# A token block's own tiles arrive feature-major, their squares are summed by TensorE, and each half of a block waits for its own weights

**Trace summary.** One profiled execution on the slowest core, in us unless ns is written; L12 is line 12 of the kernel. 1 busy time (PEld: TensorE's weight loads), 2 busy tenths in 40 slices (PEclk: granted clock), 3 DMA queues, 4 the chain that ended last, 5 costly groups with the idle time before them and its releaser, 6 DMA issues.

```text
span 394.9 us, 6051 instructions; the slowest of 8 cores (393.4 to 394.9 us)
## 1 busy us (share of the span) xinstructions
PE 369.8 (94%) x2230; PEld 301.3 (76%) x2230; DVE 208.9 (53%) x465; ACT 178.2 (45%) x368; POOL 89.4 (23%) x84
## 2 busy tenths in 40 slices
PE   0869999999999999999999999996998999999995
PEld 0646777888888888888888888885786888788884
DVE  2342333784666613788325864255587667511654
ACT  3653535761554421625437523164586676601400
POOL 3200000432222101062350800007345455000000
PEclk9989999999999999999999999999799999999999
DMA  7998856248878645764449064141456874510322
GB/s 211 319 289 279 235 140 182 72 171 187 171 151 179 104 134 156 240 192 152 167 137 294 27 169 137 28 125 49 150 174 178 249 211 125 171 44 2 107 108 106
DMA packets 40642, 62.41 MB, mean 158 GB/s; under 512 B 17604, under 2 KB 22212, under 8 KB 39588
## 3 DMA queue, kind: packets, MB, share of 16 engines
q1 hardware_dynamic: 40612, 62.02, 54.8%
HBM read 57.29 MB, written 7.01 MB: 163 GB/s over the span
## 4 chain that ended last, share of the span: by engine, by line
PE 89%; DMA 3%; ACT 3%; DVE 2%; issue 1%; SPq 0%; POOL 0%; DVEq 0%; ACTq 0%
PE banks L313 23%; PE banks L314 22%; PE banks L315 22%; PE banks L789 6%; PE banks L811 5%; PE banks L776 4%; DMA x_third<-x_rows 2%; PE banks L628 2%; PE banks L601 2%; ACT scores L1096 1%; PE banks L578 1%; PE banks L752 1%; DMA v_win<-v_rows 1%; PE banks L638 1%; DVE scores L1433 1%
## 5 line engine op out<-in xcount | busy, mean ns | idle before, releaser
L313 PE MATMUL banks<-w_a,act_hi 128*128 128x512 f32 x160 | 64.3, 402 | 1.7 <-DVE w_b L1153 1.7
L314 PE MATMUL banks<-w_a,act_hi 128*128 128x512 f32 x160 | 63.0, 394 | 0.0
L315 PE MATMUL banks<-w_a,act_lo 128*128 128x512 f32 x160 | 62.9, 393 | 0.0
L896 ACT ACTIVATE w_a<-w_raw 128x512 fp32r<-128x512 f32 x64 | 38.4, 628 | 46.8 <-DMA w_raw<-weights 38.6
L1153 DVE TENSOR_TENSOR w_a<-w_raw,w_a 128x512 fp32r<-128x512 f32 x56 | 37.4, 691 | 25.4 <-ACT w_a L896 25.4
L555 POOL TENSOR_TENSOR bias<-mask,bias 128x440 f32<-128x440 f32 x32 | 37.0, 1162 | 32.4 <-DMA bias<-bias_tables 32.4
L313 PE MATMUL banks<-act_hi,w_a 128*128 128x512 f32 x96 | 38.0, 395 | 0.0
L315 PE MATMUL banks<-act_hi,w_a 128*128 128x512 f32 x96 | 37.5, 390 | 0.0
L314 PE MATMUL banks<-act_lo,w_a 128*128 128x512 f32 x96 | 37.4, 390 | 0.0
L313 PEld LDWEIGHTS banks<-w_a,act_hi 128*128 128x128 f32 x160 | 30.4, 190 | 8.2 <-DVE w_b L1153 1.8
L522 POOL TENSOR_TENSOR h_rstd<-h_meansq,minus_half 128x8 f32<-128x8 f32 x14 | 23.9, 1709 | 52.1 <-DVE h_meansq L1203 52.1
(11 more groups left out here) (134 smaller groups left out, 667.7 us busy)
## 6 DMA issues: line engine op xcount, KB each, us to landing
w_raw<-weights SPq DMA_DIRECT2D x72, 256.0 KB, 4.2
w_mod<-w_mod SPq DMA_DIRECT2D x8, 1024.0 KB, 8.0
bias<-bias_tables SPq DMA_DIRECT2D x32, 220.0 KB, 3.3
x_t<-x_rows SPq DMA_DIRECT2D x8, 512.0 KB, 5.8
w_gate<-w_gate SPq DMA_DIRECT2D x8, 512.0 KB, 6.0
x_cols<-x_columns SPq DMA_DIRECT2D x6, 512.0 KB, 8.5
v_win<-v_rows SPq DMA_DIRECT2D x12, 240.0 KB, 4.1
v_rows<-v_sb SPq DMA_DIRECT2D x32, 80.0 KB
```

The source lines that it names most:

```text
L313: nc.tensor.matmul(bank, left[0], right[0], start=first, stop=False)
L314: nc.tensor.matmul(bank, left[0], right[1], start=False, stop=False)
L315: return nc.tensor.matmul(bank, left[1], right[0], start=False, stop=last)
L896: nc.scalar.activation(w_slot(n)[:, 0, :], raw[n % RAW][:], ACT.Copy).then_inc(w_hi, 1)
```

**Timings so far.**

| | before |
|---|---|
| time, three runs | 399.13 us median (398.07 to 420.49) |
| the profiled execution's own time | 396.69 us |
| its span, slowest core | 394.9 us (cores 393.4 to 394.9) |
| TensorE matmul, busy share of the span | 94% |
| TensorE in the chain that ended last | 89% |
| VectorE, ScalarE, GpSimd busy | 53%, 45%, 23% |
| DMA engines' busy share, 10 to 25 us | 0.96 to 1.00 |
| TensorE granted clock, 20 to 25, 25 to 30, 30 to 40 us | 1.00, 0.66, 1.00 |

**Reference program.**

```python
h = rms_norm(x, norm_g) * (1.0 + scale) + shift      # scale, shift = parts of silu(c) @ w_ada + b_ada
z = h @ w_in                                          # 1024 -> 3584
a_u, a_v, a_g, b_q, b_k, b_v, b_g = split(z)
...                                                   # spatial gating of a_*, windowed attention of b_*
new_x = x + gate * (concat(out_a, out_b) @ w_out)
```

**Change tried.** The host sends the own tokens a second time, feature-major, in four pieces of two feature blocks each (x_first), in place of the four token-major tiles, which are no longer loaded here. ScalarE squares the even block of a pair, VectorE the odd one and adds the two; TensorE sums over the partitions by a product with ones, tile by tile. One power on GpSimd makes all four tiles' factors; TensorE spreads them along the free axis, ScalarE copies them to rstd_bc, and VectorE multiplies each feature block by it. ScalarE writes the rounded part straight from x_T; VectorE makes the full value and then the remainder. Only block 0's modulation sum stands before the first product; that of block j+1 stands within the key half of block j. Each half of a block waits for its own weight split.

```diff
 B_MOD, QUADS = 4, 4
-B_X = ((7, 1), (0, 5), (2, 3), (6, 1))
+B_SUMS, B_FIRST = (0, 1, 2, 3), 5
...
     x_d = inp("x_rows", [TILES, P, D])
+    x_first_d = inp("x_first", [KT // 2, P, 2 * FIRST * P])
...
-    minus_half = sb("minus_half", [P, 16])
+    minus_half, ones = sb("minus_half", [P, 16]), sb("ones", [P, 2])
...
-
-    (*w_mod, xn_T), (k_T,) = overlay(
-        "at_keys", [(f"w_mod{i}", [P, KT, 2 * P], F32) for i in range(3)] + [("xn_T", [P, KT, FIRST * P], F32)],
+
...
+    (_, squares_T, rstd_bc), streaming, spreading, gating, attending = overlay(
         "at_stream",
-        [("normed_first", [P, D], F32), ("start_pad", [P, D], F32)]
-        + [(n, [P, D], F32) for n in ("x_third", "second_pad", "normed_second", "third_pad", "x_fourth")],
+        [("first_pad", [P, 2 * D], F32), ("squares_T", [P, KT, FIRST * P], F32), ("rstd_bc", [P, FIRST * P], F32)],
         [("x_cols", [P, KT, P], F32), ("hf0", [P, GROUPS * P], F32), ("hf1", [P, GROUPS * P], F32)]
...
@@ -341,16 +325,16 @@
         def _(sp):
             def load_x(t):
                 if t >= FIRST + 2:
-                    sp.wait_ge(x_squared, x_square_count(t - 2))
-                elif t >= FIRST:
-                    sp.wait_ge(*x_norm_count(t - FIRST))
+                    sp.wait_ge(x_squared, t - FIRST - 1)
                 sp.dma_start(x_place(t)[:], x_d[t]).then_inc(x_arrived(t)[0], 16)
 
+            def load_first(i):
+                sp.dma_start(x_T[:, 2 * i:2 * i + 2].rearrange("p k c -> p (k c)"), x_first_d[i]
+                             ).then_inc(x_first_in[i], 16)
+
             def load_columns(t):
 
-                if t == FIRST:
-                    sp.wait_ge(x_turned, 2)
...
@@ -373,15 +357,14 @@
 
 
             sp.dma_start(cols[:], cols_d).then_inc(cols_in, 16)
-            for t in range(FIRST):
-                load_x(t)
+            for i in range(KT // 2):
+                load_first(i)
             load_mod(0)
-            load_mod(1)
             for j in range(KT):
                 load_w(2 * j)
                 load_w(2 * j + 1)
-                if j + 2 < KT:
-                    load_mod(j + 2)
+                if j + 1 < KT:
+                    load_mod(j + 1)
 
             load_x(FIRST)
             load_columns(FIRST)
...
@@ -506,12 +489,13 @@
             nc.gpsimd.affine_select(out=ident[:], in_=ident[:], compare_op=ALU.not_equal, fill=1.0, base=0,
                                     pattern=[[-1, P]], channel_multiplier=1).then_inc(ident_ready, 1)
             nc.gpsimd.memset(cond_st[:], 0.0).then_inc(cond_cleared, 1)
+            nc.gpsimd.memset(ones[:], 1.0).then_inc(ones_ready, 1)
...
@@ -521,8 +505,9 @@
                     pool.wait_ge(qk_normed, i - 1)
                 nc.gpsimd.tensor_tensor(h_rstd[:, i % 2], h_meansq[:, i % 2], minus_half[:, 0:H], ALU.pow).then_inc(rooted, 1)
 
-            for t in range(FIRST):
-                root_x(t)
+            pool.wait_ge(first_meaned, 1)
+            nc.gpsimd.tensor_tensor(x_rstd[:, 0:FIRST], x_meansq[:, 0:FIRST], minus_half[:, 0:FIRST], ALU.pow
+                                    ).then_inc(first_rooted, 1)
             for t in range(FIRST, FIRST + 2):
                 root_x(t)
             for i in range(FIRST):
...
@@ -568,20 +553,9 @@
 
         @block.tensor
         def _(pe):
-            def turn_x(t, half):
-                if half == 0:
-                    pe.wait_ge(*x_norm_count(t))
-                if t == LATE:
-                    pe.wait_ge(*taken(0, half))
-                for k in range(4):
-                    at = (4 * half + k) * P
-                    last = nc.tensor.transpose(banks[:, B_X[t][half], k * P:(k + 1) * P],
-                                               normed_place(t)[:, at:at + P], ident[:])
-                last.then_inc(x_turned, 1)
-
             def spread_rstd(t):
...
@@ -612,9 +586,13 @@
 
 
             pe.wait_ge(ident_ready, 1)
-            for t in range(FIRST):
-                for half in range(2):
-                    turn_x(t, half)
+            pe.wait_ge(ones_ready, 1)
+            for i in range(KT // 2):
+                pe.wait_ge(pair_added, i + 1)
+                for t in range(FIRST):
+                    last = nc.tensor.matmul(banks[:, B_SUMS[t], 0:2], squares_T[:, 2 * i, t * P:(t + 1) * P],
+                                            ones[:], start=(i == 0), stop=(i == KT // 2 - 1))
+            last.then_inc(first_summed, 1)
 
             def sum_mods(j):
 
...
@@ -639,19 +617,26 @@
                                             start=True, stop=True)
                 last.then_inc(mods_turned, 1)
 
-            for j in range(2):
-                sum_mods(j)
-                turn_mods(j)
+            sum_mods(0)
+            pe.wait_ge(first_rooted, 1)
+            for t in range(FIRST):
+                last = nc.tensor.transpose(banks[:, B_FIRST, t * P:(t + 1) * P],
+                                           x_rstd[:, t:t + 1].to_broadcast([P, P]), ident[:])
+            last.then_inc(first_spread, 1)
+            turn_mods(0)
             for j in range(KT):
-                pe.wait_ge(w_split, 2 * j + 2)
                 pe.wait_ge(h_split, j + 1)
                 for weights, first_banks, done in ((w_a, FIRST_K, k_done), (w_b, FIRST_V, v_done)):
+                    pe.wait_ge(w_split, 2 * j + 1 + int(weights is w_b))
                     for t, bank in enumerate(first_banks):
                         last = tile_product(t, bank, weights, j)
                         if j == KT - 1:
                             last.then_inc(done, 1)
-                    if j + 2 < KT:
-                        (sum_mods if weights is w_a else turn_mods)(j + 2)
+                        if j + 1 < KT and weights is w_a:
+                            if t == 1:
+                                sum_mods(j + 1)
+                            if t == FIRST - 1:
+                                turn_mods(j + 1)
                     if j == KT - 1 and weights is w_a:
                         spread_rstd(FIRST)
 
...
@@ -918,25 +898,20 @@
                 nc.scalar.activation(cond_tanh[:], cols[:, C_COND:C_COND + 2 * KT], ACT.Tanh, scale=0.5
                                      ).then_inc(cond_tanhed, 1)
 
-            def take_x(t, half):
-                act.wait_ge(x_turned, 2 * t + half + 1)
-                nc.scalar.activation(xn_T[:, 4 * half:4 * half + 4, t * P:(t + 1) * P],
-                                     banks[:, B_X[t][half]].rearrange("p (k c) -> p k c", k=4), ACT.Copy
-                                     ).then_inc(x_taken_act, 1)
-
-            def make_first_h(j):
-
+            def square_even(i):
+                act.wait_ge(x_first_in[i], 16)
+                nc.scalar.activation(squares_T[:, 2 * i], x_T[:, 2 * i], ACT.Square).then_inc(even_squared, 1)
+
+            def take_first():
+                act.wait_ge(first_spread, 1)
+                nc.scalar.activation(rstd_bc[:], banks[:, B_FIRST], ACT.Copy).then_inc(first_taken, 1)
+
+            def round_first_h(j):
+
+                act.wait_ge(x_scaled, j + 1)
                 act.wait_ge(cols_made, j + 1)
-                if j == 0:
-                    for half in range(2):
-                        act.wait_ge(*taken(FIRST - 1, half))
-                if j >= 2:
-                    act.wait_ge(h_split, j - 1)
-                nc.scalar.activation(hf[j % 2][:, 0:FIRST * P], xn_T[:, j, :], ACT.Identity, scale=a_col[:, 0, j:j + 1],
-                                     bias=b_col[:, 0, j:j + 1]).then_inc(h_made, 1)
-                act.wait_ge(h_made, j + 1)
-                nc.scalar.activation(act_hi[:, j, 0:FIRST * P], hf[j % 2][:, 0:FIRST * P], ACT.Copy
-                                     ).then_inc(h_rounded, 1)
+                nc.scalar.activation(act_hi[:, j, 0:FIRST * P], x_T[:, j], ACT.Identity, scale=a_col[:, 0, j:j + 1],
+                                     bias=b_col[:, 0, j:j + 1]).then_inc(h_rounded, 1)
 
             def round_h(t, half):
                 s = h_seq(t, half)
...
@@ -982,25 +957,15 @@
 
 
             tanh_cond()
-            square_x(0)
-            norm_x(0)
-            square_x(2)
-            norm_x(2)
-            take_x(0, 0)
-            norm_x(3)
-            take_x(0, 1)
-            take_x(1, 0)
-            take_x(1, 1)
-            take_x(2, 0)
-            take_x(3, 0)
+            for i in range(KT // 2):
+                square_even(i)
             take_mods(0)
-            make_first_h(0)
-            take_mods(1)
             round_w(0)
-            round_w(1)
-            for j in range(1, KT):
-                make_first_h(j)
-                round_w(2 * j)
+            take_first()
+            for j in range(KT):
+                if j:
+                    round_w(2 * j)
+                round_first_h(j)
                 round_w(2 * j + 1)
                 if j + 1 < KT:
                     take_mods(j + 1)
...
@@ -1154,17 +1119,9 @@
```

(132 more changed lines are left out.)

**Forecast.** TensorE was taken to bound the kernel from about 26 us on. Start 5.3 us earlier, less 0.7 for blocks and 0.3 for low clock: net 4.3, 0.3 lost further on, so 4.0 from 398.6 makes 394.6 us, range 390.8 to 398.6.

**After the run.** Change in run time: +0.35%.

The changed kernel takes 399.65 us (median of 20 runs), the kernel before 398.61 us. The ratio is 1.0035, with a 95% interval of 1.0022 to 1.0047: the change makes the kernel slower by about 1.4 us. Two disturbed runs of the kernel before, 420.49 and 449.45 us, are in its median and not in the ratio. The forecast was 394.6.

What follows compares the result with a forecast made beforehand.

Steps and rivals of the forecast that it cites:

- 5.3 us forecast at the start: Before the first product: summed new start of 20.2 us, 5.3 us earlier than 25.55.
- 1.0 was allowed: Among the products: 0.1 us for each of seven blocks, 0.7, and 0.3 more for the low clock.
- removes the wait for the second modulation sum: Before the first product: this wait goes, listed with transposes, normalising copies and second weight half; no size of its own.
- It just fits; 0.1 us for each of seven blocks.: Within block j: block j+1's columns fit under nine value products, 2.1 us; 0.7 allowed in all.
- New start at 20.2 us: First product: a chain summed from like operations of the trace starts it at 20.2 us, against 25.55.
- the last pair's addition: At the start: last pair at 12.0 us, then square and add on VectorE 1.4.
- from the spreading of the factors to the first product: At the start: spreading and copy 1.6 us, columns, one weight split and scaling 1.9, rounding 0.8, subtraction 0.7.
- Sums of squares and mean: At the start, between the last pair's square and add and the power: 1.0 us.
- 0.3 more for the low clock: First products at 0.43 us each against 0.23; TensorE does less before them, so 0.3 us more lost.
- Time at the head of a stage bound by TensorE reaches the end: From about 26 us on: time saved before the first product reaches the end nearly whole; 0.3 us lost further on.
- The wait by halves: Before the first product: the wait for the second weight half goes; no size of its own.
- the strongest way to the other side: Column chain misses by 1 us in seven blocks, low clock takes 2 more: 402.3 us; no chance of its own.

**Why the prediction was wrong.**

**The main cause.** The forecast was 394.6 us, 4 us faster; the kernel became 1.4 us slower. Its first product does start earlier, by 2.0 us (median of the cores, 24.48 to 22.48). It gives this back among the products: from the first product to the spreading of the next tile's factors it takes 52.42 us, before 48.23. So of 5.3 us forecast at the start 2.0 came, and among the products 4.2 us were lost where 1.0 was allowed. The main cause of the loss is that the modulation sums, which make each block's columns, now run only one block ahead. On the slowest core they account for 3.6 of the 4.8 us by which this stretch grew: 0.29 us at the start of each of seven blocks, whose columns come late, and 1.6 us for a seventh sum among the products. The other 1.2 us is block 0 at the low clock. With the sums put two blocks ahead again, and all else of the change kept, the kernel took 395.96 us, 3.7 us less than the changed kernel (4.7 if each is set against the kernel before timed beside it), and that stretch 48.94 us.

**The step that failed first: "removes the wait for the second modulation sum".** It was counted as a gain at the start and not counted as work elsewhere. The gain was real: with the second sum back at the start, the first product came 1.0 us later (median 23.45 us against 22.48). But before, two of eight sums ran while TensorE had no product to do; after, one. The other is now among the products, where a sum takes 1.00 us of the chain and its turn, the four small products that put a block's columns in place, 0.34, and the products right behind them take 0.43 and 0.34 in place of 0.23. Before, a block with a sum took 6.51 us and block 6, which had none left, 4.92, so the seventh sum costs 1.6 us; after, block 6 has one and takes 6.80.

**"It just fits; 0.1 us for each of seven blocks."** The forecast was that making a block's columns and factors would just fit under the nine value products of the block before. The chain of columns, rounding and subtraction was sized rightly (2.1 us forecast; 30.34 to 32.32 in the timeline, so 2.0), and TensorE waits a mere 0.02 us for its end. But "just in time" was too late here: the weight load of the next product did not run ahead, and the first product took 0.50 us in place of 0.23. That product does not even read the remainder; only the third does, but the wait stands before all three. The step from block to block grew from 6.51 to 6.80 us, three times the allowance. With the sum merely one tile earlier within its block the step was 6.49 and the kernel took 398.24 us, 1.4 us less.

**"New start at 20.2 us".** It was 22.98 on the core from which the 25.55 was read, so 2.6 us were gained and not 5.3. The sum was right up to the last pair's addition (forecast 13.4, at 12.76 + 0.69 = 13.45 in the timeline), and again from the spreading of the factors to the first product (5.0 us forecast; 17.87 to 22.98, so 5.1). The 2.8 us lie between. Sums of squares and mean were priced at 1.0 us, but the sums ended at 16.01, 2.6 us after the addition. And it left out that the modulation sum, 1.86 us, stands between them and the spreading in TensorE's order, where it had only the power, 0.8. Both ran at the low clock by their durations: a later modulation sum takes 1.00 us, and weight loads of 0.33 us fell to 0.19. Transposes added to keep TensorE busy did not mend this: the modulation sum still took 1.93 us, on the slowest core its weights landed only at 15.4, and the first product started at 22.82 (median). What the start would take at the full clock no run shows. Reading one core also flattered the gain: 25.55 was the latest start of the eight, their median was 24.48.

**"0.3 more for the low clock".** Too small. The kernel before has about as many products at 0.43 us in block 0 (six, after the change five). What the change adds to the low clock is above all block 1's modulation sum, which took 1.87 us there in place of 1.00. Block 0 took 9.39 us against 8.22 on the slowest core, and 8.78 against 8.08 in the median of the eight. With transposes added from the start on, block 0 ran at 0.23 us a product, in 6.79 us, and the kernel took 398.08 us, 1.6 us less. The gain did not add to that of the sums two blocks ahead: both together took 395.78.

**What was right.** Time at the head of a stage bound by TensorE reaches the end: 2.3 us lost at the end of the first stretch was 2.15 at the last result. The wait by halves is also worth having: with a wait for both weight halves before a block's first product the changed kernel took 404.82 us. And the strongest way to the other side, the column chain missing its window, was the right rival; only its size was 0.3 us a block and not 1.

**What stays open.** The traces put the gain from the sums two blocks ahead over the kernel before at 0.4 us by the end of the first stretch and 1.2 us at the last result, the times at 3.3 us. Two profiled executions of before, 396.69 and 397.12 us, are shorter than its medians in the three comparisons, 398.4 to 399.3. The cores' spans, on record for every run timed beside the kernel with the sums two blocks ahead, say part of it. On average over the 13 runs of before the median core took 394.82 us and the slowest 397.36, 2.5 more; in its two profiled executions the slowest is only 0.7 and 0.5 us above the median core. With the sums two blocks ahead it was 392.75 and 394.20. So 2.1 us of the gain are in the median core, and 1.1 us in how far the slowest falls behind; why a core falls behind no trace shows.

**What to carry to other kernels.**

Work that a change takes from in front of the first product does not vanish: look where it goes, and price it there if that place is already full. Here an operand that arrived just when TensorE needed it came 0.27 us too late, since the weight load did not run ahead; keep such chains one whole block ahead, or start them earlier in the block. Both took the loss away here. And write out the order of each engine's queue before summing a chain: here the power was done and the spreading still stood behind a modulation sum.

**What the runs showed of the hardware.**

A product of 128x128 squares with a two-column matrix of ones took as long as one with 512 columns: each of the 16 is two pairs of load and matmul in the trace, and the 32 pairs took 6.9 us, 0.22 us a pair, so 0.43 us a product, with weight loads of 0.33 us; the first products with the weights, 512 columns and one pair each, were also 0.43 us apart with loads of 0.33. After the added transposes, loads of the same kind took 0.19 us, on the core shown.

The page lists the granted clock of the changed kernel as 1.00 from 0 to 30 us, although the products there were 0.43 us apart and the loads took 0.33 us, the very durations that the kernel before has where 0.66 is listed; from 28.9 us on the products were 0.23 apart. So at the beginning of these traces the durations tell the clock, not its column. The Trainium skill (TensorE: Matmul & The Clock Gate, "What's actually happening") says that the default state is throttled and that activity releases it; the changed kernel's first 28 us agree with the default, in durations, and it stayed at that pace while TensorE worked without a break on the sums of squares from 9.04 to 16.01 us.

The lost 0.27 us at a border with a wait of 0.02 us was not expected. The Trainium skill (TensorE: Matmul & The Clock Gate, "Step-by-step: what each phase is for") says that the next tile's weights load while this tile's matmul runs; the trace agrees inside a block, where the loads of 0.19 us are hidden in the pace of 0.23, and shows the loss where the wait keeps the load back.
